# Output projection by column halves, a fifth down unit, re-sequenced expert loads and rotation tables on VectorE in a two-layer hybrid trunk

## What was changed

- The rotation tables of the state-space tiles are built by VectorE at the start of `drive`; GpSimd keeps the angle powers (`build_turns`) only.
- The output projection goes by column halves: both token tiles over the first half of the weights, then both over the second. Each half of the weights frees its ring slot by itself, and the gate and up halves of a unit lie behind each other, so that each waits for one slot.
- A fifth space for down units: half of it is the space of the routing tables, half is `x`, whose content is by then in the accumulators. The addresses around it move.
- The first half of the fourth down unit is loaded before the second gate/up unit, and the fifth down unit ahead of the fourth gate/up unit. The second choice of slots (`pick(1, 1)`) moves ahead of the first scaling of gathered rows.

```diff
--- before.py
+++ after.py
@@ -96,7 +96,7 @@
-UNITS_A, UNITS_B = 3, 4
+UNITS_A, UNITS_B = 3, 5
 NUNIT = 2 * NQUAD
@@ -314,7 +314,7 @@
-        ARENA = 21824
+        ARENA = 22016
         arena = sb("arena", [P, ARENA])
@@ -352,11 +352,11 @@
-        braw = (at(0, 2, STILES, GRP), at(11368, 2, STILES, GRP))
-        craw = (at(512, 2, CH_T, 2, NST), at(11880, 2, CH_T, 2, NST))
+        braw = (at(0, 2, STILES, GRP), at(11520, 2, STILES, GRP))
+        craw = (at(512, 2, CH_T, 2, NST), at(12032, 2, CH_T, 2, NST))
         bbar = (at(1536, 2, STILES, GRP), at(5120, 2, STILES, GRP))
         btmp = (at(2048, 2, STILES, GRP), at(5632, 2, STILES, GRP))
-        bwide = (at(2560, 2, STILES, 2 * GRP), at(9536, 2, STILES, 2 * GRP))
+        bwide = ([at(2560, STILES, 2 * GRP), at(3072, STILES, 2 * GRP)], [at(13056, STILES, 2 * GRP), at(11520, STILES, 2 * GRP)])
         squared = at(14144, TT, D)
@@ -373,7 +373,7 @@
         squared2 = at(5120, TT, D)
-        xg = at(11368, TT, KC, P)
+        xg = at(11520, TT, KC, P)
         fourth_down = at(0, B_UNIT)
@@ -384,8 +384,9 @@
         down = at(8448, D)
-        first_gate_up = at(13632, A_UNIT)
-        summed = at(13632, TT, D)
+        first_gate_up = at(13824, A_UNIT)
+        fifth_down = [at(9472, 2 * D), x[:, :, :].rearrange("p t d -> p (t d)")]
+        summed = at(13824, TT, D)
         last_down = [ssm_w[:, 0:4, :, :].rearrange("p i m s -> p (i m s)"), hT[:, :, :].rearrange("p c s -> p (c s)")]
@@ -396,7 +397,8 @@
         r1 = at(11296, 16, TT)
-        count = at(13416, 3, NE)
+        count = at(13568, 3, NE)
+        rank1, weight = at(13664, TT, NE), at(13728, TT, NE)
         logitsT = at(5120, SEQ)
@@ -448,7 +450,7 @@
                 flat = ringA[:, 2 * k - 2:2 * k, :].rearrange("p s n -> p (s n)")
-            return flat.rearrange("p (e u n) -> p e u n", e=QUAD, u=2)
+            return flat.rearrange("p (u e n) -> p e u n", e=QUAD, u=2)
@@ -456,7 +458,7 @@
                 return fourth_down[:, e * D:(e + 1) * D]
-            return last_down[e // 2][:, e % 2 * D:(e % 2 + 1) * D]
+            return (last_down, fifth_down)[k - 3][e // 2][:, e % 2 * D:(e % 2 + 1) * D]
@@ -547,13 +549,12 @@
                         sp.wait_ge(gate_up_free[k], use_a(l, n))
-                    elif k == 0:
+                    elif n == 0:
                         sp.wait_ge(modulated, upto(l, modulated, 2 * STILES))
                         sp.wait_ge(o_psum, upto(l, o_psum, 4))
-                    else:
-                        sp.wait_ge(free_a[2 * k - 2], (l + 1) * A_FIRST)
-                        sp.wait_ge(free_a[2 * k - 1], (l + 1) * A_FIRST)
                     for u, w in enumerate((w_gate, w_up)):
+                        if 0 < n < UNITS_A:
+                            sp.wait_ge(free_a[2 * k - 2 + u], (l + 1) * A_FIRST)
                         sp.dma_start(gate_up_unit(k)[:, :, u, :], w[lq, :, :, c:c + D]).then_inc(gate_up_loaded[k], 16)
@@ -567,9 +568,11 @@
                         sp.wait_ge(merged_ready, upto(l, merged_ready, TT))
-                    else:
-                        sp.wait_ge(y_used, upto(l, y_used, STILES))
-                        sp.wait_ge(logitsT_psum, upto(l, logitsT_psum, 1))
+                    elif k == 4:
+                        sp.wait_ge(gather_ready, upto(l, gather_ready, 2))
+                        sp.wait_ge(squares2, upto(l, squares2, TT))
+                        sp.wait_ge(xg_ready, upto(l, xg_ready, TT))
+                        sp.wait_ge(rank_psum, upto(l, rank_psum, 1))
                     if k < 2:
@@ -578,8 +581,16 @@
                         for i in range(2):
-                            sp.dma_start(last_down[i][:, 0:2 * D].rearrange("p (e n) -> p e n", e=2),
-                                         w_down[lq, :, 2 * i:2 * i + 2, c:c + D]).then_inc(down_loaded[k], 16)
+                            if n == 3:
+                                if i == 0:
+                                    continue
+                                sp.wait_ge(logitsT_psum, upto(l, logitsT_psum, 1))
+                            load_down_half(n, i)
+                def load_down_half(n, i):
+                    dst = (last_down, fifth_down)[n % UNITS_B - 3][i]
+                    sp.dma_start(dst[:, 0:2 * D].rearrange("p (e n) -> p e n", e=2),
+                                 w_down[l * NQUAD + n // 2, :, 2 * i:2 * i + 2, n % 2 * D:(n % 2 + 1) * D]).then_inc(down_loaded[n % UNITS_B], 16)
@@ -598,15 +609,19 @@
                 load_a_cols(A_OUT + 1, layer_at["out"], 512)
+                sp.wait_ge(y_used, upto(l, y_used, STILES))
+                load_down_half(3, 0)
                 load_gate_up(1)
                 load_down(2)
                 load_gate_up(2)
                 load_down(3)
+                load_down(4)
                 load_gate_up(3)
                 for n in range(4, NUNIT, 2):
                     load_gate_up(n)
                     load_gate_up(n + 1)
-                    load_down(n)
+                    if n > 4:
+                        load_down(n)
                     load_down(n + 1)
@@ -693,28 +708,11 @@
             build_turns(0, [turn_tmp[0][:, i, :] for i in range(4)])
+            pool.drain().then_inc(turns_built, 1)
             for l in range(DEPTH):
-                lo, hi = turn_tab[:, 0, :, :, :], turn_tab[:, 1, :, :, :]
-                for j in range(STILES):
-                    if j == 0 and l:
-                        pool.wait_ge(ssm_wT_psum, upto(l, ssm_wT_psum, 4))
-                    if j >= 2:
-                        pool.wait_ge(turned_back, upto(l, turned_back, j - 1))
-                    a = bc(hi[:, :, j, :], 3, 16)
-                    for k, dst in enumerate((tab_u, tab_v)):
-                        b = bc(bc(lo[:, k, j, :], 1, 16), 1, 2)
-                        pool.tensor_tensor(dst.rearrange("p i (a b) -> p i a b", b=16), a, b, ALU.mult).then_inc(pool_chain, done.add())
-                    pool.wait_ge(pool_chain, done.n)
-                    pool.tensor_tensor(turn[:, j % 2, 0, :], tab_u[:, 0, :], tab_v[:, 1, :],
-                                       ALU.subtract).then_inc(table_ready, 1)
-                    pool.tensor_tensor(turn[:, j % 2, 1, :], tab_u[:, 1, :], tab_v[:, 0, :],
-                                       ALU.add).then_inc(table_ready, 1)
-                    pool.wait_ge(table_ready, upto(l, table_ready, 2 * j + 2))
                 if l + 1 < DEPTH:
+                    pool.wait_ge(table_ready, upto(l, table_ready, 2 * STILES))
                     half = STILES * 16
...
@@ -1265,8 +1263,20 @@
+                def table(j):
+                    lo, hi = turn_tab[:, 0, :, :, :], turn_tab[:, 1, :, :, :]
+                    a = bc(hi[:, :, j, :], 3, 16)
+                    for k, dst in enumerate((tab_u, tab_v)):
+                        b = bc(bc(lo[:, k, j, :], 1, 16), 1, 2)
+                        TTN(dst.rearrange("p i (a b) -> p i a b", b=16), a, b, ALU.mult).then_inc(dve_chain, done.add())
+                    dve.wait_ge(dve_chain, done.n)
+                    TTN(turn[:, j % 2, 0, :], tab_u[:, 0, :], tab_v[:, 1, :], ALU.subtract).then_inc(table_ready, 1)
+                    TTN(turn[:, j % 2, 1, :], tab_u[:, 1, :], tab_v[:, 0, :], ALU.add).then_inc(table_ready, 1)
                 def drive(j):
+                    table(j)
                     cos, sin = (bc(turn[:, j % 2, i, :], 1, 2) for i in range(2))
@@ -1310,6 +1320,8 @@
+                dve.wait_ge(turns_built, l + 1)
+                dve.wait_ge(ssm_wT_psum, upto(l, ssm_wT_psum, 4))
                 tile(0)
@@ -1366,7 +1378,7 @@
                     if l + 1 < DEPTH:
-                        dve.wait_ge(turns_built, l + 1)
+                        dve.wait_ge(turns_built, l + 2)
                     dve.wait_ge(glu_gate_tanh, upto(l, glu_gate_tanh, tt + 1))
@@ -1443,7 +1455,7 @@
                 dve.wait_ge(dve_chain, done.n)
-                oh1, oh2, routed, weight, tmp, rank1 = (rt[:, i, :, :] for i in range(1, 7))
+                oh1, oh2, routed, tmp = (rt[:, i, :, :] for i in (1, 2, 3, 5))
@@ -1492,15 +1504,15 @@
                 dve.wait_ge(dve_chain, done.n)
+                pick(1, 1)
                 gathered_out(0)
                 weigh(0, 0)
-                pick(1, 1)
                 weigh(1, 1)
                 dve.tensor_reduce(count[:, 0, :], bank(1, TT * NE, 2 * TT * NE).rearrange("p (t e) -> p e t", t=TT), AXX, ALU.add).then_inc(dve_chain, done.add())
                 dve.wait_ge(dve_chain, done.n)
-                dve.tensor_reduce(v[15][:, 0:1], count[:, 0, :], AXX, ALU.max).then_inc(dve_chain, done.add())
-                dve.wait_ge(dve_chain, done.n)
-                TS(rmany[:, l:l + 1], v[15][:, 0:1], float(SLOT), None, ALU.is_gt).then_inc(counted, 1)
+                dve.tensor_reduce(count[:, 1, 0:1], count[:, 0, :], AXX, ALU.max).then_inc(dve_chain, done.add())
+                dve.wait_ge(dve_chain, done.n)
```

(34 more changed lines are left out.)

## The computation

```python
for l in range(DEPTH):                                  # DEPTH = 2
    h = rmsnorm(x, norm_mix_g[l])
    q_c, kv_c, k_r, u, gates = jnp.split(h @ w_in[l], COL_SPLITS, axis=-1)
    y_attn = mla_branch(q_c, kv_c, k_r, cos, sin, ...)  # 8 heads, block-causal softmax
    y_ssm = s5_branch(u, ...)                           # 32 groups x 64 complex states
    g = jax.nn.sigmoid(gates).reshape(bsz, seq, 2, D_MODEL)
    merged = g[:, :, 0, :] * y_attn + g[:, :, 1, :] * y_ssm
    x = x + merged @ w_out[l]
    h = rmsnorm(x, norm_ffn_g[l])
    x = x + hier_moe(h, ...)                            # top group, then top 2 of 8 experts

def hier_moe(...):
    ...
    for e in range(32):
        hidden = jax.nn.silu(t @ w_exp_gate[e]) * (t @ w_exp_up[e])
        out = out + (hidden @ w_exp_down[e]) * combine[:, e:e + 1]
```

## The kernel as it stood

| | before |
|---|---|
| median of three runs | 973.41 us (967.72 to 973.68) |
| the profiled execution | 974.31 us, its span 972.5 us, mean granted clock 0.917 |
| PE busy | 811.4 us (83%) |
| DVE busy | 397.2 us (41%) |
| ACT busy | 179.2 us (18%) |
| POOL busy | 166.7 us (17%), of it 76.2 us in L708, 64 products of 1211 ns |
| DMA moved | 258.04 MB, mean 265 GB/s |
| issues of expert loads | gate and up 2048 KB each, 64 in all; down 24 of 2048 KB and 16 of 1024 KB |

### One profiled run, no edit

How to read it: one execution, slowest core, us unless ns; L and a number is a source line. 1 busy time by engine, 2 the same in 40 slices (tenths; PEclk the granted TensorE clock), 3 DMA queues, 4 the chain that set the end, 5 groups by cost and what they waited for, 6 DMA issues and landing times.

```text
span 972.5 us, 10267 instructions
## 1 busy us (share of the span) xinstructions
PE 811.4 (83%) x4032; PEld 401.0 (41%) x4032; DVE 397.2 (41%) x794; ACT 179.2 (18%) x439; POOL 166.7 (17%) x224
## 2 busy tenths in 40 slices
PE   6697989998989966776689989899898996867666
PEld 5453435543455422333156444454345451333222
DVE  5869996603052201110048999771305220111001
ACT  3022315320021100000021233453001110000000
POOL 3445532500000000000053555220000000000000
PEclk9798999998999979988799999999999997887789
DMA  9820422079269999999995223124956799999994
GB/s 267 273 104 0 174 86 87 1 274 398 106 259 396 408 409 409 408 409 410 409 324 200 87 82 130 50 86 162 391 224 259 293 409 410 409 409 409 409 409 173
DMA packets 94163, 258.04 MB, mean 265 GB/s; under 512 B 22352, under 2 KB 24480, under 8 KB 93600
## 3 DMA queue, kind: packets, MB, share of 16 engines
q1 hardware_dynamic: 92800, 257.28, 68.9%
q10 hardware_dynamic: 1312, 0.06, 0.1%
HBM read 256.27 MB, written 1.05 MB: 265 GB/s over the span
## 4 chain that ended last, share of the span: by engine, by line
SPq 33%; PE 33%; DVE 16%; DMA 10%; issue 4%; ACT 2%; PEldq 1%; PEld 1%; DVEq 0%
SPq L557 20%; PE psum L1592 11%; PE psum L1944 6%; SPq L574 6%; DMA arena<-in_w_exp_up 5%; DMA ringA<-in_w_out 4%; SPq L581 3%; SPq L577 3%; PE psum L2005 2%; PE psum L1994 2%; DVE arena L1274 2%; DVE arena L1273 1%; PE psum L1744 1%; DVE arena L1281 1%; PE psum L1731 1%
## 5 line engine op out<-in xcount | busy, mean ns | idle before, releaser
L1592 PE MATMUL psum<-ringA,hT 128*128 128x512 f32 (+1 forms) x384 | 153.6, 557 | 0.8 <-issue 0.8
L2005 PE MATMUL psum<-ringA,arena 128*32 128x512 f32 x640 | 92.4, 732 | 52.0 <-DMA ringA<-in_w_exp_up 50.6
L708 POOL TENSOR_TENSOR arena<-turn_tab 128x512 f32<-128x512 f32 x64 | 76.2, 1211 | 158.8 <-DVE ringB L1290 155.1
L1509 DVE SCALAR_TENSOR_TENSOR arena<-arena,psum 128x256 f32<-128x256 f32 x16 | 6.7, 421 | 235.2 <-ACT arena L997 235.2
L1592 PEld LDWEIGHTS psum<-ringA,hT 128*128 128x128 f32 x384 | 70.1, 194 | 78.9 <-issue 78.9
L2005 PE MATMUL psum<-arena 128*32 128x512 f32 x384 | 58.6, 765 | 36.9 <-DMA arena<-in_w_exp_up 36.9
L1592 PE MATMUL psum<-ringA,arena 128*128 128x512 f32 (+1 forms) x176 | 75.6, 588 | 1.4 <-ACT arena L820 1.1
L2005 PEld LDWEIGHTS psum<-ringA,arena 128*32 128x32 f32 x640 | 26.5, 130 | 117.3 <-issue 117.3
L1994 PE MATMUL psum<-arena 128*128 128x128 f32 x512 | 64.2, 286 | 6.7 <-issue 4.0
L1994 PEld LDWEIGHTS psum<-arena 128*128 128x128 f32 x512 | 61.6, 201 | 19.2 <-issue 19.2
L1944 PE MATMUL psum<-ringA,hT 128*128 128x512 f32 x128 | 60.6, 634 | 5.9 <-DMA ringA<-in_w_out 5.4
(11 more groups left out here) (253 smaller groups left out, 1027.3 us busy)
## 6 DMA issues: line engine op xcount, KB each, us to landing
ringA<-in_w_exp_gate SPq DMA_DIRECT2D x20, 2048.0 KB, 23.6
ringA<-in_w_exp_up SPq DMA_DIRECT2D x20, 2048.0 KB, 23.6
ringB<-in_w_exp_down SPq DMA_DIRECT2D x16, 2048.0 KB, 23.8
ringA<-in_w_in SPq DMA_DIRECT2D x24, 1024.0 KB, 8.2
arena<-in_w_exp_gate SPq DMA_DIRECT2D x12, 2048.0 KB, 23.8
arena<-in_w_exp_up SPq DMA_DIRECT2D x12, 2048.0 KB, 23.7
arena<-in_w_exp_down SPq DMA_DIRECT2D x8, 2048.0 KB, 23.7
ringA<-in_w_glu SPq DMA_DIRECT2D x8, 1024.0 KB, 8.8
```

Source lines behind the costliest of these rows:

```text
L708: pool.tensor_tensor(dst.rearrange("p i (a b) -> p i a b", b=16), a, b, ALU.mult).then_inc(pool_chain, done.add())
L1592: last = mm(dst, lhs(c), rhs(c), start=c == 0, stop=c == n - 1, **kw)
L2005: last = mm(psum[e * SLOT:(e + 1) * SLOT, par, :], gathered[:, c0 + c, e * SLOT:(e + 1) * SLOT], unit[:, e, :, c, :], start=c0 + c == 0, s ...
```

## Expected

Expert-weight loads were taken to bound the expert stage and VectorE the state-space stage. Tables 4, output projection 4 and stream 5 sum to 13 us per layer, 26 in all, less some small waits: 949 us, range 937 to 961.

## Timing with the edit

Run time went down by 2.7%.

The changed kernel takes 944.83 us (median of four runs, 943.57 to 947.27), against 973.54 us for the kernel before beside it: a ratio of 0.9732 (95% interval 0.9703 to 0.9762), 28.7 us less. The profiled execution spans 943.0 us instead of 972.5, at a mean granted clock of 0.935 instead of 0.917.

The account below looks back on a forecast made before the run.

Parts of the forecast that it names:

- The stream: Expert load queue: a fifth down unit, 2.1 MB loaded in a gap, takes 5.1 us per layer off the saturated stream.
- The output projection: Output projection by column halves: starts some 2 us earlier and avoids the slow start, 4 us per layer.
- The tables: State-space stage, tables on VectorE: tiles gain 5 to 6 us, softmax steps may cost 1 to 2; net 4 per layer.
- the term for the tiles: State-space tiles: a bound tile goes from 7.3 to 6.8 us; twelve tiles give 5 to 6 us per layer.
- The adverse case: State-space tiles: broadcast products take VectorE 1.2 us, a tile 8.3; 24 us or more lost against 18 gained, about 981 us.

## Review

### Why the prediction was right, and where its terms were off

The forecast was 949 us, 24.4 us below the 973.41 measured before; the changed kernel took 944.83 us, 28.7 below the 973.54 beside it. The measured gain has three causes of like size. Each undone alone in the changed kernel costs: the fifth down space 11.2 us (956.03), the tables on VectorE 8.4 us (953.26), the projection by column halves 8.1 us (952.88); together 27.7 of the 28.7 us. So the outcome has no single main cause: 2.1 MB of expert weights per layer are loaded in a gap of the queue instead of in a stage that ends when its bytes have landed; VectorE's set-up and tiles no longer run beside GpSimd's tables; and the projection no longer waits for the second half of its weights. Which of the three is the largest is not shown. The undoings were measured in other series, beside which the kernel before took 971.2 to 971.4 us instead of 973.5; against those, the three cost 13.4, 10.7 and 10.2 us, and each difference is uncertain by some 4 to 5 us (an estimate from the intervals of the ratios). The early load of half of the fourth down unit, the separate release of the two slots and the earlier choice of slots were not undone by themselves.

- **The stream.** The prediction took 5.1 us per layer for the fifth unit, its bytes at 409 GB/s. In the traces, the time from a layer's first gate/up products to its last is 192.1 to 192.4 us in every kernel with four spaces and 186.7 to 188.4 us in every one with five: 3.7 to 5.7 us, on average 4.6 (192.2 less 187.6). The mechanism was right and the size nearly so. In the two traces that differ in this alone the stretches give 3.7 and 3.9 us, 7.6 of the 11.2 by the medians.
- **The output projection.** It said 4 us per layer: the wait for the second half of the weights (2.6 us) gone, and the first products no longer slow. With the token-tile order restored, both slots of the ring released at its end again, the kernel took 8.1 us more, 4 per layer. The trace has both parts back: a wait of 2.77 us and 15.67 us for products that take 14.0 without it. The granted clock over the projection of layer 0 and the steps just behind it (235.87 to 272 us) was 0.92 before, where part of the time ran at the 1.2 GHz level, and 1.00 (2.4 GHz) changed (224.95 to 258); before the slow products TensorE had waited 2.6 us. Most of the saving reaches the end: the stream restarts only when the first expert products have freed a gate/up space, and these come behind the projection and the router. With the token-tile order back, these products came 5.3 and 4.7 us later after tile 10, and the stretch behind them was 1.7 and 1.1 us shorter.
- **The tables: the total near, by luck, the place wrong.** It took 5 to 6 us per layer from twelve bound tiles, less 1 to 2 us between the softmax steps, 8 us in all. The move alone brought 12.4 us to the kernel before, and its undoing cost the changed one 8.4. Like tiles took 6.8 us against 7.3, as said, but fewer were bound than it counted. The measured stretches give 3.1 us (seven intervals of layer 0) and 2.6 us (ten of layer 1). From tile 0 to tile 3 of layer 0 VectorE does not set the time (it waits over 6 us there in both kernels), and the stretch got no shorter (29.5 us before, 30.3 changed). After tile 10 the tables on VectorE cost 0.5 to 0.8 us in layer 0 and 1.1 to 3.4 us in layer 1, more in layer 1 than allowed for, though such rows move by 3 us by themselves. So the term for the tiles was mis-sized: in the trace of the move alone they give 5.7 us in both layers, and 1.8 after what the later steps give back. The rest came from a place that the prediction did not look at.
- **What it missed: the head of layer 0.** Before the tiles VectorE scales the input matrices, and GpSimd built its first two tables beside that. Products of 128x256 took 0.94 us instead of 0.42, and the first product of tile 0 came at 42.7 us; with the tables moved it comes at 36.2. Of these 6.6 us, 5.3 are VectorE's own chain. TensorE waited 6.73 us for that chain and then ran at a granted clock of 0.50 (1.2 GHz), so that its two steps behind it took 4.0 us instead of 2.3. With GpSimd keeping all tables and only its first one held back until VectorE was through, the kernel took 966.08 us against 971.24, and the slow products were gone. So about half of what the tables brought (5.2 us of 8.4 to 12.4) is the end of this one collision, not less work.
- **The adverse case** was that the broadcast products would take VectorE 1.2 us as they took GpSimd. They took 0.68 (64 of them, 683 ns on average), about 0.6 from start to start.

The Trainium skill's "SBUF — State Buffer", section "Who interferes with whom", says that a VectorE instruction with two inputs in SBUF contends with a GpSimd instruction that reads SBUF, and that the one that comes second is held up. The traces agree: two-input products of VectorE took 0.94 us beside GpSimd's two-input products and 0.42 without them.

What stays open: whether the undoing of the tables (8.4 us) and the move alone (12.4 us) really differ; the move alone lies between 8.0 and 15.7 us by its interval, so chance is enough. Where the part of the fifth space's 11.2 us lies that the stretches of the stream do not show (3.6 us) is not shown. Nor was it tried why the fifth space shortened the stretch by 3.9 us in layer 0 and up to 5.5 us elsewhere.

### What to carry to other kernels

When two engines that slow each other work side by side, look at the mean time of one instruction shape with and without the neighbour, over the whole kernel and above all in serial set-up chains, not only in the loop in question: here holding back two tables by 6.5 us gave 5 us for no work saved. A slow chain can cost twice: the engine that waits for it may come back at its lower clock. Where a stage is bound by the bytes of a saturated queue, one more space that can be filled in an earlier gap was worth about its bytes over the rate (4.6 us measured on average, 5.1 by the bytes). Where the order of products is free, begin with the half of the weights that lands first.

### What the runs showed of the hardware that was not expected

Even instructions of VectorE on two elements per partition stretched beside GpSimd: in the head of layer 1 of the kernel before one took 0.98 us and another 0.70, where they take 0.17 in the changed kernel. The trace of the kernel before:

```profile
507.07 0.98 DVE L1053 TENSOR_SCALAR norm<-norm 128x2 f32<-128x2 f32 x1
507.96 0.15 DVE L1054 TENSOR_SCALAR norm<-norm 128x2 int32<-128x2 int32 x1
508.15 0.70 DVE L1056 TENSOR_SCALAR norm<-norm 128x2 int32<-128x2 int32 x1
```

And of the changed kernel:

```profile
487.65 0.17 DVE L1051 TENSOR_SCALAR norm<-norm 128x2 f32<-128x2 f32 x1
487.72 0.16 DVE L1052 TENSOR_SCALAR norm<-norm 128x2 int32<-128x2 int32 x1
487.92 0.17 DVE L1054 TENSOR_SCALAR norm<-norm 128x2 int32<-128x2 int32 x1
```

GpSimd in the kernel before at that time:

```profile
505.95 2.06 POOL L708 TENSOR_TENSOR arena<-turn_tab 128x512 f32<-128x512 f32 x2
508.10 0.73 POOL L710 TENSOR_TENSOR arena<-arena 128x256 f32<-128x256 f32 x1
```

The 0.98 us end at 508.05, as the second of GpSimd's two products of 1.03 us each does (508.01), and the 0.70 us run beside its next sum of 0.73. In these rows the length follows GpSimd's instruction and not VectorE's own, so a chain of small dependent instructions suffers more than its size would let one expect. Not every one is held: the one between them took 0.15 us.
